# Mixers' first products: every second chunk of weights split, its low half made by an adding transfer

**Profiler page.** One profiled execution on the slowest core, in us unless ns is written; L12 is line 12 of the kernel. 1 busy time (PEld: TensorE's weight loads), 2 busy tenths in 40 slices (PEclk: granted clock), 3 DMA queues, 4 the chain that ended last, 5 costly groups with the idle time before them and its releaser, 6 DMA issues.

```text
span 1871.5 us, 27092 instructions
## 1 busy us (share of the span) xinstructions
PE 1786.2 (95%) x10038; PEld 1437.7 (77%) x10038; DVE 1236.3 (66%) x1903; ACT 872.1 (47%) x1421; POOL 255.6 (14%) x262
## 2 busy tenths in 40 slices
PE   7999999989999999999989999998999999899998
PEld 6676667679998856668578998656899874679987
DVE  7996746555667893756556566565677746566775
ACT  4224455464344422445455445446555543555553
POOL 4015553010000002455111000100100000010000
PEclk9999999999999999999999999999999999999999
DMA  6445442445556444444254666431455644235664
GB/s 162 135 131 157 135 158 91 156 127 171 160 183 190 114 131 130 158 135 158 78 170 144 186 184 192 142 119 57 135 173 181 196 149 124 68 113 171 181 189 136
DMA packets 192359, 274.61 MB, mean 147 GB/s; under 512 B 25616, under 2 KB 129540, under 8 KB 192228
## 3 DMA queue, kind: packets, MB, share of 16 engines
q1 hardware_dynamic: 191364, 269.86, 47.1%
q0 software_dynamic: 864, 3.02, 0.5%
HBM read 271.78 MB, written 1.05 MB: 146 GB/s over the span
## 4 chain that ended last, share of the span: by engine, by line
PE 86%; DVE 6%; ACT 3%; issue 2%; SPq 1%; DMA 0%; POOL 0%; DVEq 0%; ACTq 0%; POOLq 0%
PE bank L402 52%; PE bank L400 24%; DVE WL L1178 2%; PE bank L676 2%; PE bank L590 1%; PE bank L1034 1%; ACT WH L1465 1%; PE bank L598 1%; PE bank L877 1%; PE bank L492 1%; PE bank L1054 1%; ACT HTH L1465 1%; DVE HTL L2179 1%; PE bank L647 0%; PE bank L659 0%
## 5 line engine op out<-in xcount | busy, mean ns | idle before, releaser
L1178 DVE TENSOR_TENSOR WL<-W,WH 128x1024 fp32r<-128x1024 f32 x312 | 382.3, 1225 | 251.5 <-ACT WH L1465 243.1
L1465 ACT ACTIVATE WH<-W 128x1024 fp32r<-128x1024 f32 x332 | 351.8, 1060 | 273.9 <-PE bank L402 241.3
L402 PE MATMUL bank<-HTH,WH 128*128 128x256 f32 x1536 | 439.7, 286 | 13.2 <-issue 5.2
L402 PE MATMUL bank<-HTL,WH 128*128 128x256 f32 x1536 | 435.9, 284 | 0.0
L402 PE MATMUL bank<-HTH,WL 128*128 128x256 f32 x1536 | 435.9, 284 | 0.0
L402 PEld LDWEIGHTS bank<-HTH,WH 128*128 128x128 f32 x1536 | 296.0, 193 | 18.1 <-issue 11.6
L402 PEld LDWEIGHTS bank<-HTL,WH 128*128 128x128 f32 x1536 | 296.0, 193 | 0.2
L402 PEld LDWEIGHTS bank<-HTH,WL 128*128 128x128 f32 x1536 | 296.0, 193 | 0.0
L402 PE MATMUL bank<-WH,HTL 128*128 128x512 f32 x672 | 262.0, 407 | 0.0
L402 PE MATMUL bank<-WH,HTH 128*128 128x512 f32 x480 | 193.6, 403 | 17.6 <-ACT M L1594 11.4
L402 PE MATMUL bank<-WL,HTH 128*128 128x512 f32 x480 | 188.9, 394 | 0.0
(11 more groups left out here) (405 smaller groups left out, 2445.6 us busy)
## 6 DMA issues: line engine op xcount, KB each, us to landing
W<-in_w_in SPq DMA_DIRECT2D x132, 512.0 KB, 3.7
W<-in_ffn_w_gate_up SPq DMA_DIRECT2D x176, 256.0 KB, 3.3
W<-in_w_up SPq DMA_DIRECT2D x176, 256.0 KB, 3.5
W<-in_ffn_w_down SPq DMA_DIRECT2D x44, 512.0 KB, 4.3
W<-in_w_down SPq DMA_DIRECT2D x44, 512.0 KB, 4.3
W<-in_w_out SPq DMA_DIRECT2D x32, 512.0 KB, 3.3
W<-in_ssm_w_glu SPq DMA_DIRECT2D x16, 512.0 KB, 4.3
W<-in_x_w_kv SPq DMA_DIRECT2D x16, 512.0 KB, 3.9
```

The costliest lines, as they stand in the source:

```text
L402: m = pe.matmul(out, at_a(a[x]), at_b(b[y]), start=(start and i == 0), stop=(stop and i == 2), skip_group_check=True)
L1178: eng.tensor_tensor(WL[:, m % HSLOTS, 0:width], W[:, n % RSLOTS, 0:width], h, ALU.subtract)\
L1465: copy = lambda dst, src, scale=1.0: act.activation(dst, src, ACT.Copy, scale=scale)
```

**Old kernel.**

- median of three runs: 1872.24 us (1869.12 to 1878.97)
- the profiled execution: 1873.33 us, span 1871.5 us
- TensorE busy: 1786.2 us, 95%
- VectorE busy: 1236.3 us, 66%
- ScalarE busy: 872.1 us, 47%
- GpSimd busy: 255.6 us, 14%
- bytes moved: 274.61 MB, mean 147 GB/s
- chain that ended last: TensorE 86%: the three-product line L402 52%, the f32 line L400 24%
- a chunk of w_in, issue to landing: 512 KB, 3.7 us

**Computes.**

```python
h = rmsnorm(x, norm_mix[l])
(u_ssm, q_lat, kv_lat, k_rope, hg_q, hg_f, hg_i, hg_g, gate_logits) = jnp.split(h @ w_in[l], split_at, axis=-1)
y_ssm = s5_mixer(u_ssm, ...)
y_mla = mla_mixer(q_lat, kv_lat, k_rope, ...)
y_hg = hgrn2_mixer(hg_q, hg_f, hg_i, hg_g, ...)
gates = jax.nn.sigmoid(gate_logits).reshape(bsz, s, N_BRANCH, D_MODEL)
merged = gates[:, :, 0] * y_ssm + gates[:, :, 1] * y_mla + gates[:, :, 2] * y_hg
x = x + merged @ w_out[l]
```

**Patch.** Within a group of hf, hq, kv, ql, hi and hg, the chunks of rows 2 and 6 (of 8 blocks of 128 rows, two in a chunk) become split ones, in hf of layer 0 only that of row 6; the others stay whole. The split chunk of a pair is loaded ahead of the whole one and used after it. Its low half is made in another way than elsewhere: ScalarE writes -W to WL in float32r and W to WH, and then GpSimd issues a transfer from HBM that reads the same weights once more and adds them to WL. The slot of W comes free when ScalarE has made its copies. mix_half, before made behind the latents' norm, is made ahead of these products, one half at a time, with GpSimd's first adding transfers between and after the halves. GpSimd's constants and rope angles of layer 0 move behind the last adding transfer. Some of ScalarE's calls no longer copy chunks ahead, and it copies the first ones at named places instead.

```diff
@@ -319,14 +319,24 @@
             return sum(16 * len(c[1]) for c in chunks[n % RSLOTS:n + 1:RSLOTS])
         def low_done(m):
-            who = "dve" if splits[m][1] == "dve" else "pool"
-            return f"low_{who}", sum(1 for _, w in splits[:m + 1] if (w == "dve") == (who == "dve"))
+            who = splits[m][1]
+            if who == "dma":
+                return f"low_dma{m % HSLOTS}", 16 * sum(1 for _, w in splits[m % HSLOTS:m + 1:HSLOTS] if w == "dma")
+            if who == "dve":
+                return "low_dve", sum(1 for _, w in splits[:m + 1] if w == "dve")
+            return "low_pool", sum(1 for _, w in splits[:m + 1] if w in ("pool", "both"))
         def high_done(m):
             return sum(1 for _, w in splits[:m + 1] if w != "both")
+        def negative_done(m):
+            return sum(1 for _, w in splits[:m + 1] if w == "dma")
         @block.tensor
@@ -358,21 +368,45 @@
             def freed(*name):
                 wait_freed(pe, name)
-            def chunk(name, srcs, k, cols, low="dve"):
+            def declare(name, srcs, k, cols, low="dve"):
                 n = len(chunks)
                 chunks.append((name, srcs, k, cols))
-                if low is None:
+                if low is not None:
+                    m = split_of[n] = len(splits)
+                    splits.append((n, low))
+                    chunk_release[n] = ("high", high_done(m)) if low == "dma" else low_done(m)
+                return n
+            def operands(n):
+                _, _, k, cols = chunks[n]
+                shaped = lambda t, i: t[:, i, 0:k * cols].rearrange("p (k n) -> p k n", k=k)
+                if n not in split_of:
                     pe.wait_ge(sem[f"w_full{n % RSLOTS}"], raw_full(n))
-                    return n, W[:, n % RSLOTS, 0:k * cols].rearrange("p (k n) -> p k n", k=k)
-                m = len(splits)
-                splits.append((n, low))
-                split_of[n] = m
+                    return shaped(W, n % RSLOTS)
+                m = split_of[n]
+                if splits[m][1] == "dma":
+                    pe.wait_ge(sem["high"], high_done(m))
                 s, v = low_done(m)
                 pe.wait_ge(sem[s], v)
-                chunk_release[n] = (s, v)
-                return n, [w[:, m % HSLOTS, 0:k * cols].rearrange("p (k n) -> p k n", k=k) for w in (WH, WL)]
+                return [shaped(w, m % HSLOTS) for w in (WH, WL)]
+            def chunk(*args):
+                n = declare(*args)
+                return n, operands(n)
+            def in_pairs(tag, wname, l, K, c0, cols, kstep, added):
+                n = {}
+                for k0 in range(0, K, 2 * kstep):
+                    for k in (k0 + kstep, k0) if k0 + kstep in added else (k0, k0 + kstep):
+                        n[k] = declare(tag, rows(wname, l, k, kstep, c0, cols), kstep, cols, "dma" if k in added else None)
+                    yield n[k0]
+                    yield n[k0 + kstep]
             def released(n, s, v):
                 if n in chunk_release:
@@ -407,12 +441,19 @@
                 for _ in token_steps(*args, **how):
                     pass
-            def token_steps(tag, wname, l, act, K, c0, cols, low="dve", kstep=2, halves=None):
+            def token_steps(tag, wname, l, act, K, c0, cols, low="dve", kstep=2, halves=None, added=()):
                 ps = [begin(*tag, tt) for tt in range(TT)]
+                if added:
+                    numbers = in_pairs(tag, wname, l, K, c0, cols, kstep, added)
                 for k0 in range(0, K, kstep):
                     src, slot = act, lambda k: k
-                    if halves and k0 // kstep % 2:
+                    if added:
+                        n = next(numbers)
+                        if k0 in added:
+                            src, slot = halves, half_slot
+                        w = operands(n)
+                    elif halves and k0 // kstep % 2:
                         n, w = chunk(tag, rows(wname, l, k0, kstep, c0, cols), kstep, cols, "both")
                         src, slot = halves, half_slot
                     else:
@@ -524,29 +565,39 @@
                 for _ in feature_steps(*args, **how):
                     pass
-            def feature_steps(tag, wname, l, act, K, c0, tiles, low="dve", kstep=2, extra=0):
+            def feature_steps(tag, wname, l, act, K, c0, tiles, low="dve", kstep=2, extra=0, halves=None, added=()):
                 cols = tiles * P + extra
                 ps = [begin(*tag, j) for j in range((tiles + 1) // 2)]
                 if extra:
                     kr = begin(*tag, "kr")
+                if added:
+                    numbers = in_pairs(tag, wname, l, K, c0, cols, kstep, added)
                 for k0 in range(0, K, kstep):
-                    n, w = chunk(tag, rows(wname, l, k0, kstep, c0, cols), kstep, cols,
-                                 low[k0 // kstep] if isinstance(low, tuple) else low)
+                    src, slot = act, lambda k: k
+                    if added:
+                        n = next(numbers)
+                        if k0 in added:
+                            src, slot = halves, half_slot
+                            pe.wait_ge(sem["mix_halves"], 2 * l + 1 + k0 // 4)
+                        w = operands(n)
+                    else:
+                        n, w = chunk(tag, rows(wname, l, k0, kstep, c0, cols), kstep, cols,
+                                     low[k0 // kstep] if isinstance(low, tuple) else low)
                     need_rows(act, k0 + kstep)
                     last = k0 + kstep == K
                     for j in range(tiles):
                         for k in range(kstep):
-                            m = product(ps[j // 2][:, (j % 2) * S:(j % 2) * S + S], w, act,
-                                        lambda a: a[:, k, j * P:j * P + P], lambda b: b[:, k0 + k, :],
+                            m = product(ps[j // 2][:, (j % 2) * S:(j % 2) * S + S], w, src,
+                                        lambda a: a[:, k, j * P:j * P + P], lambda b: b[:, slot(k0 + k), :],
                                         k0 + k == 0 and j % 2 == 0, k0 + k == K - 1)
                         if last and (j % 2 == 1 or j == tiles - 1):
                             end(m, *tag, j // 2)
                     if extra:
                         for tt in range(TT):
                             for k in range(kstep):
-                                m = product(kr[:, tt * extra:(tt + 1) * extra], act, w,
-                                            lambda a: a[:, k0 + k, tt * P:tt * P + P],
+                                m = product(kr[:, tt * extra:(tt + 1) * extra], src, w,
+                                            lambda a: a[:, slot(k0 + k), tt * P:tt * P + P],
                                             lambda b: b[:, k, tiles * P:cols],
                                             k0 + k == 0 and tt == 0, k0 + k == K - 1)
                         if last:
@@ -705,10 +756,11 @@
                 nrm += 1
                 def mixer_in(name, c0, tiles, extra=0):
-                    return feature_steps((name, l), "w_in", l, HTF, KT, c0, tiles, low=None, extra=extra)
+                    return feature_steps((name, l), "w_in", l, HTF, KT, c0, tiles, low=None, extra=extra,
+                                         halves=mix_half, added=(6,) if name == "hf" and l == 0 else (2, 6))
                 def mixer_tokens(name, c0):
-                    token_out((name, l), "w_in", l, HTF, KT, c0, 512, low=None)
+                    token_out((name, l), "w_in", l, HTF, KT, c0, 512, low=None, halves=mix_half, added=(2, 6))
                 def ssm_u(*qs):
@@ -804,7 +856,6 @@
                     token_out(("ukv", l, h), "mla_w_ukv", l, kvlT, 2, h * 512, 512, low=None)
                 if l:
                     ssm_out(l, 3)
-                pe.wait_ge(sem["mix_halves"], l + 1)
                 for n in range(2):
                     if l == 0 and n == 1:
                         ssm_out(l, 3)
@@ -1350,11 +1401,23 @@
                 s, v = low_done(m)
                 signal(pool.tensor_tensor(low, raw, high.bitcast(F32), ALU.subtract), s, v)
+            def add_chunk(m):
+                n, _ = splits[m]
+                _, (src,), k, cols = chunks[n]
+                pool.wait_ge(sem["negative"], negative_done(m))
+                dst = WL[:, m % HSLOTS, 0:k * cols].rearrange("p (k n) -> p k n", k=k)
+                pool.dma_start(dst, src, accum_op=ALU.add).then_inc(sem[low_done(m)[0]], 16)
             def split_to(upto):
                 for m in range(lows[0], min(upto, len(splits))):
                     if splits[m][1] == "both":
                         both_parts(m)
+                        lows[0] = m + 1
+                    elif splits[m][1] == "dma":
+                        add_chunk(m)
                         lows[0] = m + 1
                     else:
                         low_parts(pool, "pool", lows, m + 1)
```

(29 more changed lines are left out.)

**Outcome.** Run time went up by 0.77%.

The changed kernel took 1890.43 us in the median of 8 runs (1881.18 to 1896.32) against 1874.46 us before; the ratio is 1.0077, 95% interval 1.0054 to 1.0101. It is slower, by 0.8%, where 1862 us was forecast, a gain of 0.55% on the 1872.24 us known then. The execution profiled after the change took 1894.73 us, span 1892.9 us.

The account below looks back on a forecast made before the run. TensorE's chain in the mixers was the bound: 5.6 us (token), 6.5 (feature) and about 1 (kv) make 13.1, about 11.6 after the CT loss, less 1 to 2 for late adding transfers; 1862 us expected, between 1856 and 1880.

Parts of the forecast that it names:

- nothing but TensorE counts, if its feed keeps up: Mixers of both layers: TensorE has no gap in the first products, so shorter products count unless their feed falls behind.
- 11.6 us of its products' time: Mixers: 13.1 us from split products, less what is lost at the first y product's wait for CT in layer 0.
- 1 to 2 us for late copies: Mixers: taken off the gain for adding transfers that come late where ScalarE is still at other work: 1 to 2 us.
- The size of a split product: Mixers: token chunks save 0.7 us each, feature chunks 0.59 us (2.88 against 3.47), narrow kv chunks about 1 us together.
- The price of an adding transfer: Mixers' weight loads: 1.89 us per 512 KB chunk, 5.7 us per pair against some 6.2 us of TensorE, if priced as copies.
- the strongest counter-argument of the prediction: Mixers' loads: adding costs twice a copy, a pair takes 7.6 us, TensorE waits in most of 21 pairs; time 1884 us.
- The wait for CT: First y product, layer 0: VectorE finishes CT at 64.54 us, so only 0.32 of 1.77 us gained ahead can be kept.

**Why the prediction was wrong.**

**The main cause.** ScalarE runs in program order, and the change put its first copies of weights ahead of the evictions (copies out of PSUM) that the rest of the mixers waits for. In the first layer it waited for a chunk to land and copied it twice before it took the first state-space inputs out of PSUM, at 37.42 in place of 34.25 us, and the first product hf started 3.2 us late; in the second layer the same order cost 2.5 us at hf and 1.4 us at hi, whose banks ScalarE emptied only behind a copy that had waited for its load. With the first copies moved behind the first of these evictions (and one more chunk of hf left whole), the kernel took 1877.27 us, ratio 1.0004 (0.998 to 1.0028) to the kernel before, where the change as made has 1.0077 (1.0054 to 1.0101). In that ratio the slowdown is gone. Chunks left whole do not do it alone: with all of hf and hq whole and the first copies ahead of a later eviction the ratio was 1.0058 (1.0032 to 1.0084). Of the fall of 13 us the order accounts in the mixers' traces for about 5 us; the other 8 us lie behind the mixers, where the profiled execution of the change as made ran stretches at a low granted clock and that of the edited kernel did not. That the copies' order is behind those too is not shown.

**The step that failed: nothing but TensorE counts, if its feed keeps up.** The prediction read a TensorE without gaps as the only limit and counted 11.6 us of its products' time as gained, less 1 to 2 us for late copies. It put at nothing what the new copies and halves do to the other work of ScalarE, VectorE and GpSimd. The chain of waits shows the longest path, but not how close the next one runs. In the second layer VectorE's recurrence was 1.0 us behind being the limit: it freed the PSUM bank of the first y product at 671.93 us, and the product hg, which takes that bank, started 1.0 us later. With the recurrence where it was, quicker products ahead of hg could gain 1 us there and no more. With the change VectorE freed the bank at 680.86 us, 8.9 us later: 3.8 us were lost before the second layer, 2.5 us with ScalarE's order in it, and 2.6 us as products of the recurrence went from 1.23 to as much as 2.18 us while GpSimd read SBUF for its new work. In the kernel with the later copies, an edit that reads that bank some 8 us earlier took hi and hg from 30.7 to 24.9 us, with no load or product changed. The kernel's time did not show it, at a ratio of 1.0009 (0.998 to 1.0038): in the profiled execution the first layer lost 3.5 us more, and later stretches ran at a low clock.

**The 1 to 2 us for late copies.** The prediction named ScalarE as the risk, but in the other direction: it priced adding transfers that come late because ScalarE is still at other work. What cost most was that the other work came late because ScalarE was at the copies: 5.7 us at the two starts. It reappears wherever a copy precedes an eviction: with hf and hq left whole, TensorE stood 4.8 and 5.6 us before hi, and the kernel was 0.58% slower than before.

**The size of a split product.** Right for the wide chunks: 2.87 against the 2.88 us forecast for feature chunks, 2.73 us for token chunks. Wrong for kv, whose narrow part of 32 columns (kr) costs more in three products: a chunk with it took 2.75 us split and 2.63 us whole, a loss of 0.1 us each where 1 us in all was to be gained.

**The price of an adding transfer.** Half right, and not what decided. The sum assumed the price of a copy; the transfers took 1.9 times the engine time of a plain MB and landed in 7.1 us, so the strongest counter-argument of the prediction, twice a copy's price, had its price right (the change makes 23 pairs of chunks, though, not 21). But its path was wrong: with transfers of an eighth of the size the kernel stayed at 1.0076 (1.0052 to 1.0101). With later copies as well, small transfers brought the first layer's third y product from 139.3 to 134.2 us, but the time stayed the same, 0.9998 (0.9974 to 1.0022) beside 1.0004 with whole ones.

**The wait for CT.** The prediction took 1.5 us off because VectorE finishes CT, which the first y product needs, just ahead of that product. With the copies late, TensorE waited 1.3 us there with whole transfers and 2.9 us with small ones, so the step was right, but it was the only such deadline that was looked for.

**What was not seen at all.** A wait of TensorE can cost more than itself: behind 2.4 us of waiting ahead of hg the granted clock was 0.50 for some 3 us, and the next chunk took 5.37 us in place of 3.43; behind 2.6 us of waiting in the first layer the clock stayed at 1.00. GpSimd's constants, moved behind the transfers, delivered the norm of the latents at 142.7 us, against 135.8 us before; with small transfers, and the norm at 140.8 us, TensorE waited 2.7 us for the copies that need it.

**Where the gain went.** With small transfers, later copies, the earlier read of y and GpSimd's constants back in front, the kernel was faster than before, 1874.96 against 1880.34 us beside it, ratio 0.9969 (0.9949 to 0.9988), its mixers 6 us ahead at the second layer's third y product, about half of the 11.6 us forecast. That kernel leaves most of each low half out, so it is a bound and not a version to use.

**What stays open.** In the execution profiled after the change 13 of 21 us were lost behind the mixers, most in attention code that the change does not touch, at a granted clock of 0.72 and 0.66 where it was 0.89. Why such losses come more often with some kernels was not settled. The run with later copies also left one more chunk of hf whole and moved GpSimd's first transfer in the second layer, and these were not tried apart. GpSimd's share in slowing VectorE was read from the traces and not tried by itself, and the constants' place only together with three other edits.

**What to carry to other kernels.**

A stretch in which one engine has no gap is not yet a stretch in which only that engine counts: before pricing a gain, look up when each bank and buffer that it will want next comes free, and take that slack as the cap on what quicker work ahead of it can gain. On an engine that runs in program order, a copy that waits for a load must not stand ahead of an eviction that others wait for. When a new method also moves old work (constants, norms, halves), price the moved work as well.

**What the runs showed of the hardware.**

An adding transfer from HBM into SBUF took 1.9 times the transfer engines' time of a plain load per MB, and its landing, 7.1 us for 512 KB, stood beside 4.0 us. VectorE's products of two SBUF operands went from 1.23 to as much as 2.18 us while GpSimd read SBUF, and GpSimd's own subtraction of 128x512 took 2.12 us there, 1.31 us in the first layer. Behind a TensorE wait of 2.4 us the granted clock was at its low level (0.50, 1.2 GHz) for about 3 us; behind one of 2.6 us elsewhere in the same execution it stayed at 1.00 (2.4 GHz).
